# Expert result rows through DRAM, the third matrix one chunk later, other routing products and a first norm by column

## Chip, core and metric

One core of one Trainium2 chip. The metric is the device time of one execution in microseconds, lower is better; the median of several runs is compared. The kernel runs as one program with one instruction stream per engine: TensorE (PE) for matmuls and transposes, ScalarE (ACT), VectorE (DVE), GpSimd (POOL), and SyncE (SP), which issues most transfers. Semaphores order the streams.

## What is computed

A batch of 512 tokens of width 1024 passes two dense layers (norm, attention and pooling mixer, gated output, feed-forward), then a second block (three attention branches, gates, output), then a mixture of experts and a last norm. All in fp32. The diff touches the start (norm and first projection) and the experts:

```
def hier_moe(xn, w_group, b_group, w_sub, b_sub, w1, w3, w2):
    gp = softmax(t @ w_group + b_group);  g_w, g_sel = top_k(gp, 1)      # 4 groups
    sl = (t @ w_sub[g_sel]) + b_sub;      top_p, top_e = top_k(softmax(sl), 2)
    expert_id = g_sel * 4 + top_e                                          # 16 experts
    for e in range(16):
        hid = silu(t @ w1[e]) * (t @ w3[e])
        out = out + combine[:, e:e+1] * (hid @ w2[e])
...
h = h + hier_moe(rmsnorm(h, g_ffn), ...);   return rmsnorm(h, g_final)
```

w1 and w3 are 1024 x 512, w2 is 512 x 1024 for each expert.

## The kernel before

An fp32 product is made of three products in a rounded form, fp32r: hi x hi, lo x hi, hi x lo (`product`, L790 to L792). So each operand is split: ACT copies it rounded into a hi tile (`whi`, `nThi`, `xghi`, `hthi`), DVE subtracts that from the original (`wlo`, `nTlo`, `xglo`, `htlo`). Weights come in units of 1 MB, two transfers of 512 KB each on SP's queue, into `raw` (a ring of three) and, for the experts, also `rawx` (three). A hi or lo unit is 128 x 2048.

Start: SP loads the four token tiles of `x`, then units. Each tile's norm is one DVE instruction with the gain row; that row is made by turning the gains on TensorE (L1040), copying them, storing them to `gain_rows` in DRAM and loading them back broadcast (POOL). TensorE turns the normed tiles (`turn_tile`, L812), ACT and DVE make `nThi` and `nTlo`, and the first projection ("q") begins; tiles 2 and 3 are turned in its first half.

Experts. Routing: for each token tile 24 products with 20 columns (the router weights move, the tokens stand still). DVE picks a group and two experts; matmuls with a triangular matrix (`tri`) and with ones count members before each token (L1274, L1276) and in all (L1281). Every token is listed under its two experts, each expert's list is cut into chunks of 128 slots, and a DVE calculation gives each token its two places (`spot`). In this run 16 chunks are used; `CHUNKS` = 24 is the bound. For chunk i, `one_hots` compares slot numbers to places (`hot`), 4 fp32 matmuls with `idw` give row number and weight of each slot (`slot_ids`, L1302), DVE makes `gid`, POOL gathers the 128 normed rows from `xn_rows` in DRAM by an indirect transfer into `xg` (L680, after a small product `ahead`, L678), TensorE turns them (`turn_rows`, L1311) and ACT and DVE split them.

A chunk uses six units: two each of w1 and w3 (`into`, 48 products in four parts) and w2 (`outof`). Order of TensorE in chunk i: `into` of the first two units, `slot_ids(i+1)`, `into` of the other two, `scatter` of chunk i-1 (16 matmuls by the turned one-hots `hotT`, L1336 and L1337, which add that chunk's weighted rows to all tokens through DVE, L2675), `turn_hidden` (L1344), `turn_rows(i+1)`, `outof(i)`: 12 fp32r products with unit 4, and unit 5 unsplit in fp32 (L1363). The loop runs chunks 1 to 14; chunk 0 and 15 stand outside. After the last scatter, DVE and ACT norm each tile and SP stores it (L578). Banks of PSUM, semaphores and the order of each engine's program, written by hand, set what runs beside what.

Of the kernel before, what the change touches and what calls it, by code (L numbers as in the profile page):

```python
# [7 lines left out]
F32 = mybir.dt.float32  # L8
# [94 lines left out]
SCATTER = (4, 6, 7, 2, 3, 5, 0, 1)  # L103

# [8 lines left out]
def host_constants():  # L113
# [32 lines left out]
    return {"c_tokens": pos + 1.0, "c_rowid": tiles(pos + 1.0)[:, :, 0], "c_before": before, "c_slots": np.arange(P, dtype=np.float32), "c_steps": steps,  # L146
# [4 lines left out]
def build(nc, A, out):  # L151
    with ExitStack() as ctx:
# [110 lines left out]
        msg = at(10, "msg", [P, HID2])  # L263

        hthi = at(12, "hthi", [P, 2, P], F32R)
        htwhole = at(13, "htwhole", [P, 2, P])
        htlo = at(14, "htlo", [P, 2, P], F32R)
        yhi = at(16, "yhi", [P, D], F32R)
        ylo = at(20, "ylo", [P, D], F32R)
        wr = at(20, "wr", [P, KT, ROUTES])  # L270
        wrhi = at(21, "wrhi", [P, KT, ROUTES], F32R)
        wrlo = at(22, "wrlo", [P, KT, ROUTES], F32R)
        route_b = at(23, "route_b", [P, ROUTES])
        og = at(24, "og", [P, D])
# [4 lines left out]
        idw = at(29, "idw", [P, TOK, CHUNKS, 2])  # L279
# [5 lines left out]
        spot = at(32.25, "spot", [P, 2 * TOK])  # L285
        ch = at(32.5, "ch", [P, 4, EXPERTS])
        tri16 = at(33, "tri16", [P, EXPERTS, EXPERTS])
        hot = at(34, "hot", [P, TOK, P])
        tokrow = at(36, "tokrow", [P, SEQ])
# [5 lines left out]

        sinfo = at(39.765625, "sinfo", [P, 2, 2])
        rank4 = at(39.796875, "rank4", [P, 4])
        least = at(39.875, "least", [P, EXPERTS])
# [3 lines left out]
        hotT = at(44, "hotT", [P, SEQ], F32R)  # L302
        rawx = [at(46 + 8 * n, f"rawx{n}", [P, UNIT]) for n in range(3)]
        def raw_of(U, j):

            return raw[:, (U + j) % RING, :] if j < 3 else rawx[j - 3][:, :]

        def parts(U, j):

            if j < 3:  # L310
                return whi[:, (U + j) % RING, :], wlo[:, (U + j) % RING, :]
            both = (nThi, nTlo)[j - 3]
            return tuple(both[:, k:k + 4, :].rearrange("p k n -> p (k n)") for k in (0, 4))
# [81 lines left out]
        y_hi = sem("y_hi_done")  # L395
        s_rawx = [sem(f"rawx{n}_full") for n in range(3)]
        s_xn = sem("routed_rows_stored")
        weights_set = sem("slot_weights_set")
        s_xg = sem("rows_gathered")
        gid_done = sem("row_numbers_done")  # L400
        slot_info = sem("slot_info_moved")
        hott_done = sem("turned_hot_done")
# [70 lines left out]
        gain_rows = nc.dram_tensor("gain_rows", (56, P), F32, kind="Internal").ap()  # L473
        xn_rows = nc.dram_tensor("xn_rows", (SEQ, D), F32, kind="Internal").ap()
# [4 lines left out]
        def _(sp):  # L479
# [30 lines left out]
            for t in range(TOK):  # L510
                sp.dma_start(x[:, t, :], A["x"][0, t * P:t * P + P, :]).then_inc(s_x[t], 16)
# [33 lines left out]
            def expert_of(i):  # L545
                return sp.value_load(ids[0:1, i:i + 1] if isinstance(i, int) else ids[0:1, bass.ds(i, 1)],
                                     min_val=0, max_val=EXPERTS - 1)

            def next_units(i, after):
                e = expert_of(after)  # L550
                for j in range(5):
                    sp.wait_ge(split_done, u + 5 * i + j + 1)
                    expert_unit(j, e)

            def whole_unit(i):

                e = expert_of(i)
                sp.wait_ge(y_hi, 2 * i)
                expert_unit(5, e)

# [4 lines left out]
            for j in range(3):  # L565
                sp.wait_ge(split_done, u + j - 2)
                expert_unit(j, 0)
            sp.wait_ge(placed, 1)
# [14 lines left out]
        def _(pool):  # L583
# [13 lines left out]
            pool.wait_ge(gain_turned, 1)  # L597
            rows(gain_rows[:, :], junk[0:56, 0:P], s_gain_out)
            rows(countw[:, :, :], A["c_count"][:, 0:16].partition_broadcast(P), s_const)
            rows(lamc[:, :, :], A["c_lam"].partition_broadcast(P), s_const)  # L600
            pool.wait_ge(s_gain_out, 16)
            gain_row(0, 0)
            for l in range(LAYERS):
# [10 lines left out]
                rows(prow[:, :], A["pool_scale"][l, 0:512].partition_broadcast(P), s_prow)  # L614
                pool.wait_ge(prow_used, 2 * l + 1)
# [3 lines left out]
                gain_row(0, 2 * l + 1)  # L619
                if l == LAYERS - 1:  # L620
# [45 lines left out]
            rows(tokrow[:, :], A["c_tokens"].partition_broadcast(P), s_tables)  # L666
            pool.memset(ones[:, :], 1.0).then_inc(ones_done, 1)
            for t in range(TOK):
                pool.wait_ge(xn_done, TOK * (2 * LAYERS + 1) + t + 1)
                rows(xn_rows[t * P:t * P + P, :], xnl[2][:, t, :], s_xn)  # L670
            pool.wait_ge(ones_done, 1)
            pool.wait_ge(s_xn, 16 * TOK)

            def gather(i):
# [4 lines left out]
                pool.drain()  # L679
                pool.indirect_dma_start(out=xg[:, :], out_offset=None, in_=xn_rows[:, :],  # L680
                                        in_offset=bass.IndirectOffsetOnAxis(ap=gid[:, 0:1], axis=0)).then_inc(s_xg, 16)

            gather(0)
# [3 lines left out]
            with pool.Fori(0, last) as i:  # L687
                gather(i + 1)

# [89 lines left out]
        def _(pe):  # L779
# [146 lines left out]
            def late_turns(m):  # L926


                def hook(half, j):
                    if half == 0 and j < 2:  # L930
# [93 lines left out]
            def pool_product(l, half):  # L1024
# [12 lines left out]

            pe.wait_ge(s_first, 16 * 2)
            take(0)
            nc.tensor.transpose(bank[0][0:56, 0:P], gcol[:, 0:7, :].rearrange("p n k -> p (n k)"), ident[:, :])\  # L1040
                .then_inc(bank_full[0], 1)
            for t in range(2):
                turn_tile(0, t, 0)
# [204 lines left out]
            def route(t):  # L1248
# [3 lines left out]
                for half in range(2):  # L1252
                    wait_left(half, t)
                for k in range(KT):
                    at_ = slice(t * P, t * P + P)
                    last = product(bank[t][:, 0:ROUTES], nThi[:, k, at_], nTlo[:, k, at_], wrhi[:, k, :], wrlo[:, k, :],
                                   k == 0, k == KT - 1)
                last.then_inc(bank_full[t], 1)

# [3 lines left out]
            route(1)  # L1263
            turn_tile(2 * LAYERS + 1, 3, 4)
            route(2)
            route(3)


            pe.wait_ge(member, 1)
            pe.wait_ge(s_tables, 16 * 5)  # L1270
            pe.wait_ge(ones_done, 1)
            members = ep[:, 2, :, :].rearrange("p t e -> p (t e)")
            take(0)
            nc.tensor.matmul(bank[0][:, 0:TOK * EXPERTS], tri[:, :], members, start=True, stop=False)  # L1274
            for t in range(1, TOK):
                last = nc.tensor.matmul(bank[0][:, t * EXPERTS:TOK * EXPERTS], ones[:, :],  # L1276
                                        members[:, 0:(TOK - t) * EXPERTS], start=False, stop=t == TOK - 1)
            last.then_inc(bank_full[0], 1)
            take(1)
            for t in range(TOK):  # L1280
                last = nc.tensor.matmul(bank[1][:, 0:EXPERTS], ones[:, :], members[:, t * EXPERTS:(t + 1) * EXPERTS],  # L1281
                                        start=t == 0, stop=t == TOK - 1)
            last.then_inc(bank_full[1], 1)
# [7 lines left out]
            def use(i, first, later):  # L1291

                return first if isinstance(i, int) else later

# [1477 lines left out]
```

## Time and profile before

| | |
|---|---|
| median of 3 runs | 2830.13 us (2826.76 to 2833.77) |
| the profiled execution's own time | 2828.69 us |
| its span in the profile | 2826.8 us |
| mean granted TensorE clock | 0.97 |
| busy: TensorE, DVE, ACT, POOL | 95%, 55%, 37%, 3% |
| moved by DMA | 315.03 MB, mean 111 GB/s |

The span runs from the first to the last instruction that the profile shows; the rest of the time lies around it. A granted clock of 1.0 is 2.4 GHz, 0.5 is 1.2 GHz. A busy TensorE may be running at either.

### The profile page before, as it was taken

How to read it: one execution, taken by the hardware profiler on the slowest of the kernel's cores; microseconds unless marked ns; L12 is line 12 of the kernel's file. 1: busy time of each engine (PE TensorE's matmuls, PEld its weight loads, DVE VectorE, ACT ScalarE, POOL GpSimd, SP SyncE). 2: the span in 40 equal slices, each digit the busy share in tenths (PEclk: the TensorE clock that was granted, in tenths of full speed). 3: DMA queues.
4: the chain of work that ended last, by engine and by line, in shares of the span. 5: the costliest groups of instructions: out<-in, count | busy, mean ns of one | idle time of the engine just before them, and what ended most of it. 6: DMA issues, size and time to landing. Idle time of an engine off the chain costs nothing.

```text
span 2826.8 us, 33224 instructions
## 1 busy us (share of the span) xinstructions
PE 2680.3 (95%) x12325; PEld 2188.2 (77%) x12325; DVE 1541.1 (55%) x2506; ACT 1058.3 (37%) x1734; POOL 94.3 (3%) x138
## 2 busy tenths in 40 slices
PE   6999999999999999999999999999999995999997
PEld 5777887888877778888888786788777885777775
DVE  4545654444464456634444545566544444788886
ACT  4454332222244543432222343333333222555553
POOL 1000000000000000000000000200000010000110
PEclk9999999999999999999999899999999996899999
DMA  5211323232322113333232213112012242677782
GB/s 171 84 63 55 108 90 109 89 101 92 102 77 75 60 67 108 120 129 104 89 104 78 75 60 105 60 61 74 31 64 97 86 145 102 234 261 271 268 288 98
DMA packets 150792, 315.03 MB, mean 111 GB/s; under 512 B 12131, under 2 KB 59363, under 8 KB 150177
## 3 DMA queue, kind: packets, MB, share of 16 engines
q1 hardware_dynamic: 142496, 287.62, 30.1%
q0 software_dynamic: 8192, 26.01, 2.9%
q8 instruction: 67, 1.10, 0.2%
q14 instruction: 37, 0.30, 0.0%
HBM read 306.19 MB, written 6.32 MB: 111 GB/s over the span
## 4 chain that ended last, share of the span: by engine, by line
PE 76%; issue 14%; DVE 5%; ACT 4%; DMA 1%; POOLq 0%; POOL 0%; DVEq 0%; ACTq 0%
PE bank L790 22%; PE bank L792 22%; PE bank L791 21%; PE bank L1120 2%; DVE wlo L1871 2%; PE bank L1147 2%; ACT whi L1397 1%; PE bank L945 1%; PE bank L969 1%; PE bank L812 1%; PE bank L1134 1%; ACT p L1673 1%; PE bank L873 0%; PE bank L1159 0%; PE bank L956 0%
## 5 line engine op out<-in xcount | busy, mean ns | idle before, releaser
L1871 DVE TENSOR_TENSOR wlo<-raw,whi 128x2048 fp32r<-128x2048 f32 (+2 forms) x177 | 399.4, 2259 | 553.3 <-ACT whi L1397 552.8
L790 PE MATMUL bank<-whi,nThi 128*128 128x512 f32 (+1 forms) x1408 | 586.2, 416 | 3.5 <-DVE wlo L1871 2.2
L1397 ACT ACTIVATE whi<-raw 128x2048 fp32r<-128x2048 f32 (+2 forms) x177 | 333.5, 1886 | 602.1 <-PE bank L792 596.6
L792 PE MATMUL bank<-whi,nTlo 128*128 128x512 f32 (+1 forms) x1408 | 557.1, 396 | 0.0
L791 PE MATMUL bank<-wlo,nThi 128*128 128x512 f32 (+1 forms) x1408 | 555.3, 394 | 0.0
L790 PE MATMUL bank<-nThi,whi 128*128 128x512 f32 x864 | 341.8, 396 | 0.7 <-DVE nTlo L1896 0.7
L792 PE MATMUL bank<-nThi,wlo 128*128 128x512 f32 x864 | 338.4, 392 | 0.0
L791 PE MATMUL bank<-nTlo,whi 128*128 128x512 f32 x864 | 338.2, 391 | 0.0
L790 PEld LDWEIGHTS bank<-whi,nThi 128*128 128x128 f32 x1408 | 279.8, 199 | 74.6 <-issue 24.6
L792 PEld LDWEIGHTS bank<-whi,nTlo 128*128 128x128 f32 x1408 | 279.1, 198 | 56.8
L791 PEld LDWEIGHTS bank<-wlo,nThi 128*128 128x128 f32 x1408 | 280.8, 199 | 46.2
L790 PEld LDWEIGHTS bank<-nThi,whi 128*128 128x128 f32 x864 | 163.5, 189 | 35.3 <-issue 1.5
L792 PEld LDWEIGHTS bank<-nThi,wlo 128*128 128x128 f32 x864 | 163.3, 189 | 34.4
L791 PEld LDWEIGHTS bank<-nTlo,whi 128*128 128x128 f32 x864 | 163.4, 189 | 33.7
L790 PE MATMUL bank<-whi,hhi 128*128 128x512 f32 x352 | 138.9, 395 | 11.0 <-issue 11.0
L1926 DVE TENSOR_TENSOR x<-bank,x 128x512 f32<-128x512 f32 x176 | 115.6, 687 | 54.0 <-PE bank L792 52.9
L2499 DVE TENSOR_TENSOR wlo<-raw,whi 128x2048 fp32r<-128x2048 f32 x48 | 110.0, 2292 | 60.6 <-ACT whi L1774 60.6
L791 PE MATMUL bank<-wlo,hhi 128*128 128x512 f32 x352 | 138.4, 393 | 0.0
L792 PE MATMUL bank<-whi,hlo 128*128 128x512 f32 x352 | 138.3, 393 | 0.0
L1774 ACT ACTIVATE whi<-raw 128x2048 fp32r<-128x2048 f32 x48 | 92.0, 1917 | 80.9 <-PE bank L792 80.9
L1912 DVE TENSOR_TENSOR hf<-bank,sg 128x512 f32<-128x512 f32 x44 | 30.4, 692 | 132.3 <-PE bank L792 132.3
L790 PEld LDWEIGHTS bank<-whi,hhi 128*128 128x128 f32 x352 | 67.1, 191 | 25.8 <-issue 11.8
(406 smaller groups left out, 3917.3 us busy)
## 6 DMA issues: line engine op xcount, KB each, us to landing
raw<-in_w_in SPq DMA_DIRECT2D x144, 512.0 KB, 4.5
rawx<-in_w SPq DMA_DIRECT2D x96, 512.0 KB, 4.9
raw<-in_w SPq DMA_DIRECT2D x96, 512.0 KB, 6.0
raw<-in_w_ffn_in SPq DMA_DIRECT2D x88, 512.0 KB, 4.4
raw<-in_w_ffn_out SPq DMA_DIRECT2D x44, 512.0 KB, 3.9
raw<-in_w_out SPq DMA_DIRECT2D x24, 512.0 KB, 4.5
raw<-in_w_gate SPq DMA_DIRECT2D x24, 512.0 KB, 4.3
raw<-in_w_branch SPq DMA_DIRECT2D x12, 512.0 KB, 4.6
```

What stands on the lines that cost most here:

```text
L790: nc.tensor.matmul(o, lh, rh, start=first, stop=False)
L791: nc.tensor.matmul(o, lh, rl, start=False, stop=False)
L792: return nc.tensor.matmul(o, ll, rh, start=False, stop=last)
L812: last = nc.tensor.transpose(bank[b][:, k * P:k * P + P], src[:, t, f:f + P], ident[:, :])
L1120: last = nc.tensor.matmul(bank[b][:, a * w:a * w + w], queries(kind, h0 + a * heads_by(kind), i), keys2(kind, h0 + a * heads_by(kind), k0, ...
L1147: last = nc.tensor.matmul(bank[7][:, a * vw:a * vw + vw], pt2[:, a * w + kb * P:a * w + kb * P + P], values_of(kind, h0 + a * heads_by(kin ...
L1397: return nc.scalar.activation(whi[:, s, 0:width], raw[:, s, 0:width], ACT.Copy)
L1774: nc.scalar.activation(parts(STATIC_UNITS, j)[0], raw_of(STATIC_UNITS, j), ACT.Copy).then_inc(hi_done, 1)
L1871: return v.tensor_tensor(wlo[:, s, 0:width], raw[:, s, 0:width], whi[:, s, 0:width].bitcast(F32), ALU.subtract)
L1912: v.tensor_tensor(hf[:, j, :], bank[2 + j][:, :], sg[:, j, :], ALU.mult)\
L1926: v.tensor_tensor(xs, bank[b][:, :], xs, ALU.add).then_inc(bank_free[b], 1)
L2499: v.tensor_tensor(lo, raw_of(STATIC_UNITS, j), hi.bitcast(F32), ALU.subtract).then_inc(split_done, 1)
```

## The change

Start: SP loads x0, the first unit, x1 to x3, then further units. The first norm has no gain row; the gain is applied per column when the turned tile is copied (`first_hi`, `first_lo`). Tiles are turned by halves; the gains go to DRAM later, for the other norms.

Routing: the router weights stand still as 40 columns (lo and hi side by side, `wrboth`), the tokens move in 128 columns, 16 matmuls a tile; the result is copied and turned back (`turn_route`), and its two halves are added. Counts come from five fp32r matmuls. The weights of the two experts are computed later, and a gather of row 0 is issued ahead of chunk 0's.

Experts: no scatter. ACT copies a chunk's result from PSUM to `ysb` and stores it to `y_rows` in DRAM (3072 x 1024; rows 1024 and up are set first, by four transfers of 2 MB in layer 0). At the end POOL gathers two rows for each token (8 indirect transfers of 512 KB), and DVE adds them with their weights. Both w2 units are split (24 fp32r products), and `outof(i-1)` runs in chunk i.

```
@@ SP @@
-            for t in range(TOK):
-                sp.dma_start(x[:, t, :], ...).then_inc(s_x[t], 16)
             for l in range(LAYERS):
-                for parts in units_before_groups(l):
+                for n, parts in enumerate(units_before_groups(l)):
+                    for t in {(0, 0): (0,), (0, 1): (1, 2, 3)}.get((l, n), ()):
+                        sp.dma_start(x[:, t, :], ...).then_inc(s_x[t], 16)
                     unit(parts)
...
-            next_units(0, 1)
+            first_units(1)
             with sp.Fori(1, last) as i:
-                next_units(i, i + 1)
-                whole_unit(i)
-            whole_unit(last)
+                first_units(i + 1)
+                last_units(i)
+            last_units(last)
@@ POOL @@
+                if l == 0:
+                    for r in range(2 * SEQ, CHUNKS * P, SEQ):
+                        rows(y_rows[r:r + SEQ, :], A["x"][0], s_yset)
...
+            gather_rows()
+            pool.wait_ge(s_xg, 16)
             gather(0)
...
+            pool.wait_ge(s_y, 16 * last + 32)
+            pool.tensor_tensor(ahead[:, 0:1], ones[:, 0:1], ones[:, 0:1], ALU.mult)
+            pool.drain()
+            for t in range(TOK):
+                for k in range(2):
+                    pool.indirect_dma_start(out=yfin[:, 2 * t + k, :], out_offset=None, in_=y_rows[:, :],
...
@@ PE: routing @@
-                    last = product(bank[t][:, 0:ROUTES], nThi[:, k, at_], nTlo[:, k, at_], wrhi[:, k, :], wrlo[:, k, :], ...)
+                    nc.tensor.matmul(bank[t][0:2 * ROUTES, 0:P], wrboth[:, k, 0:2 * ROUTES], nThi[:, k, at_], ...)
+                for k in range(KT):
+                    last = nc.tensor.matmul(bank[t][0:2 * ROUTES, 0:P], wrboth[:, k, ROUTES:3 * ROUTES], nTlo[:, k, at_], ...)
@@ PE: a chunk @@
             def chunk(i, more_follow=True):
                 into(i, 0)
-                into(i, 1)
                 if more_follow:
-                    slot_ids(i + 1, use(i, 1, 2 * i))
-                into(i, 2)
-                into(i, 3)
+                    slot_ids(i + 1)
+                for j in range(1, 4):
+                    into(i, j)
+                if more_follow:
+                    turn_rows(i + 1)
                 if not isinstance(i, int):
-                    scatter(i, ...)
+                    outof(i - 1)
                 turn_hidden(i)
-                if more_follow:
-                    turn_rows(i + 1, use(i, 1, 2 * i + 1))
-                outof(i)
...
-            scatter(last_chunk + 1, lambda b: 2 * last_chunk + 1)
+            outof(last_chunk, True)
@@ ACT: a chunk @@
+            def results(i):
+                act.wait_ge(s_y, 16 * (i + 1))
+                for b in (6, 7):
+                    full(b, i + 1)
+                    nc.scalar.activation(ysb[:, (b - 6) * 512:(b - 6) * 512 + 512], bank[b][:, :], ACT.Copy)...
+                act.wait_ge(bank_free[7], u[7] + i + 1)
+                act.dma_start(y_rows[at_, :], ysb[:, :]).then_inc(s_y, 16)
@@ DVE @@
+                if m == 0:
+                    v.tensor_scalar(xnl[0][:, t, :], x[:, t, :], stat[:, 2, t:t + 1], None, ALU.mult).then_inc(xn_done, 1)
...
             def chunk(i, more_follow=True):
-                    split_expert(i + 1, 0)
-                    row_numbers(use(i, 2, 2 * i + 1))
-                    split_expert(i + 1, 1)
-                    split_expert(i + 1, 2)
+                    row_numbers(i + 1)
+                if not first:
+                    split_expert(i - 1, 5)
+                if more_follow:
+                    for j in range(3):
+                        split_expert(i + 1, j)
...
+            def add_results(t):
+                dve.wait_ge(s_yfin[t], 16 * 2)
+                for k in range(2):
+                    ins = v.scalar_tensor_tensor(out=x[:, t, :], in0=yfin[:, 2 * t + k, :], scalar=each(14 + k, 1)[:, t, :],
+                                                 in1=x[:, t, :], op0=ALU.mult, op1=ALU.add)
```

In TensorE's loop body before, this stands behind the products with the fourth unit (`nThi` is that unit's hi part):

```order
L792 MATMUL bank<-nThi,xglo 128x512
L1289 REGISTER_ALU x2
L1336 MATMUL bank<-yhi,hotT 128x512
L1337 MATMUL bank<-ylo,hotT 128x512
...
L1344 MATMUL bank<-ident,mh 128x128 x4
L1307 REGISTER_ALU
L1311 MATMUL bank<-ident,xg 128x128 x8
L1289 REGISTER_ALU
L1350 REGISTER_ALU
L1289 REGISTER_ALU
L790 MATMUL bank<-nTlo,hthi 128x512
```

In the same place after the change (`more` holds the sixth unit's parts, `nTlo` the fifth's):

```order
L818 MATMUL bank<-nThi,xglo 128x512
L1343 ISA
L1347 MATMUL bank<-ident,xg 128x128 x8
L1329 REGISTER_ALU
L1376 ISA
L1329 REGISTER_ALU
L816 MATMUL bank<-nTlo,hthi 128x512
...
L818 MATMUL bank<-more,htlo 128x512
L1369 MATMUL bank<-ident,mh 128x128 x4
```

The scatter is gone, the gathered rows are turned straight behind the fourth unit, the third matrix of the chunk before comes behind them, and this chunk's hidden rows are turned last.

ACT's loop body before, behind the copy of the fourth unit's hi part:

```order
L1774 ACTIVATE nThi<-rawx 128x2048
L1810 REGISTER_ALU
L1829 ACTIVATE htwhole<-bank 128x256
L1830 ACTIVATE hthi<-bank 128x256
L1816 ACTIVATE xghi<-bank 128x512 x2
L1773 REGISTER_ALU
L1774 ACTIVATE nTlo<-rawx 128x2048
L1810 REGISTER_ALU
L1838 ACTIVATE yhi<-bank,sinfo 128x512 x2
```

The same stretch of ACT's loop body after:

```order
L1864 ACTIVATE xghi<-bank 128x512 x2
L1810 ISA
L1813 ACTIVATE nThi<-rawx 128x2048
L1812 REGISTER_ALU
L1813 ACTIVATE nTlo<-rawx 128x2048
...
L1872 ACTIVATE ysb<-bank 128x512
L1858 REGISTER_ALU
L1872 ACTIVATE ysb<-bank 128x512
L1876 ISA
L1876 DMA y_rows<-ysb 128x1024
L1858 REGISTER_ALU
L1895 ACTIVATE hthi<-bank 128x512
```

ACT now issues a transfer itself, and the copy of the hidden rows (`hthi`) stands behind the result copies and that transfer.

POOL's program at its end after the change (before, it ends with the loop's branch):

```order
L689 TENSOR_TENSOR ahead<-ones 128x1
L694 DMA xg<-xn_rows,gid 128x1024
L704 REGISTER_ALU
L704 COMPARE_AND_BRANCH
L707 ISA
L708 TENSOR_TENSOR ahead<-ones 128x1
L712 DMA yfin<-y_rows,spoti 128x1024 x8
```

The eight gathers stand behind the loop and a wait for all stores of results.

## Rows read from the trace of the kernel before

**Rows 1.** Page, part 1: busy us (share of the span) and instructions, TensorE

```profile
PE 2680.3 (95%) x12325; PEld 2188.2 (77%) x12325; DVE 1541.1 (55%) x2506; ACT 1058.3 (37%) x1734; POOL 94.3 (3%) x138
```

**Rows 2.** Page, part 4: the chain that ended last, by engine

```profile
PE 76%; issue 14%; DVE 5%; ACT 4%; DMA 1%; POOLq 0%; POOL 0%; DVEq 0%; ACTq 0%
```

**Rows 3.** Windows: us; PE, PEld, DVE, ACT, POOL busy; clock, DMA share, GB/s

```profile
2390.00:2441.10 51.10, 33.37 (x128) 26.00 (x128) 23.48 (x23) 18.12 (x17) 3.91 (x4) 0.73 0.67 239
2441.10:2718.20 277.10, 259.68 (x1146) 202.28 (x1146) 232.69 (x265) 144.14 (x133) 26.21 (x22) 0.99 0.78 270
...
2790.00:2827.00 37.00, 21.41 (x87) 15.62 (x85) 18.38 (x29) 9.58 (x18) 0.00 (x0) 0.86 0.18 72
```

**Rows 4.** Timeline of TensorE: start, us, form; first products of chunks 1 and 15

```profile
2434.49 0.79 PE L790 MATMUL bank<-whi,xghi 128*128 128x512 f32 x1
...
2785.43 0.79 PE L790 MATMUL bank<-whi,xghi 128*128 128x512 f32 x1
```

**Rows 5.** Timeline of TensorE: first products with units 0 and 1 [idle before]

```profile
27.37 0.76 PE L790 MATMUL bank<-whi,nThi 128*128 128x512 f32 x1 [1.20 <-DVE nTlo L1896]
...
44.43 0.50 PE L790 MATMUL bank<-whi,nThi 128*128 128x512 f32 x1 [2.19 <-DVE wlo L1871]
```

**Rows 6.** Timeline of ACT: the first weight split

```profile
16.83 1.89 ACT L1397 ACTIVATE whi<-raw 128x2048 fp32r<-128x2048 f32 x1
```

**Rows 7.** Timeline of TensorE from the routes of tile 2 to chunk 0

```profile
2357.28 0.37 PE L790 MATMUL bank<-wrhi,nThi 128*128 128x20 f32 x1
...
2367.31 0.37 PE L792 MATMUL bank<-wrhi,nTlo 128*128 128x20 f32 x1
...
2374.12 1.87 PE L1281 MATMUL bank<-ep,ones 128*128 128x16 f32 x8
2382.99 1.83 PE L1302 MATMUL bank<-idw,hot 128*128 128x2 f32 x8 [7.01 <-issue]
2402.01 1.97 PE L1311 MATMUL bank<-ident,xg 128*128 128x128 f32 x8 [17.18 <-DMA xg<-xn_rows,gid]
2405.45 0.77 PE L790 MATMUL bank<-whi,xghi 128*128 128x512 f32 x1 [1.46 <-DVE xglo L2666]
```

**Rows 8.** Windows: routing, loads before chunk 0, and after one gather wait

```profile
2361.00:2390.00 29.00, 12.11 (x56) 11.84 (x55) 15.65 (x61) 4.39 (x5) 0.54 (x1) 0.50 0.02 3
2390.00:2402.00 12.00, 0.00 (x0) 0.00 (x0) 1.36 (x1) 0.00 (x0) 1.64 (x2) 0.50 1.00 393
2500.00:2508.00 8.00, 5.99 (x24) 4.89 (x23) 7.64 (x11) 1.97 (x5) 0.00 (x0) 0.79 0.46 184
```

**Rows 9.** Timeline of POOL: the first gather and one in the loop

```profile
2394.59 1.02 POOL L680 DMA_INDIRECT xg<-xn_rows,gid  x1 [8.64 <-issue]
...
2443.45 2.19 POOL L680 DMA_INDIRECT xg<-xn_rows,gid  x1 [0.85 <-issue]
```

**Rows 10.** Timeline of TensorE: a scatter's first and last product, the turn behind

```profile
2496.05 0.39 PE L1336 MATMUL bank<-yhi,hotT 128*128 128x512 f32 x1
...
2499.45 0.39 PE L1337 MATMUL bank<-ylo,hotT 128*128 128x512 f32 x1
...
2502.33 1.76 PE L1311 MATMUL bank<-ident,xg 128*128 128x128 f32 x8 [2.01 <-DMA xg<-xn_rows,gid]
```

**Rows 11.** Line L680 (the gathers): from issue to landing

```profile
DMA to landing us min/median/max: 5.2/9.1/9.5
```

**Rows 12.** Groups by form, 2441.1 to 2718.2: count, busy and mean ns, idle before

```profile
L2499 DVE TENSOR_TENSOR wlo<-raw,whi 128x2048 fp32r<-128x2048 f32 x34 | 77.9, 2293 | 37.2 <-ACT whi L1774 37.2
L1774 ACT ACTIVATE whi<-raw 128x2048 fp32r<-128x2048 f32 x34 | 65.2, 1917 | 46.1 <-PE bank L792 46.1
...
L1311 PE MATMUL bank<-ident,xg 128*128 128x128 f32 x88 | 14.1, 309 | 17.4 <-DMA xg<-xn_rows,gid 17.4
```

**Rows 13.** Timeline of SP's queue: six transfers of weights

```profile
2518.46 7.06 SPq L543 DMA_DIRECT2D raw<-in_w  x6
```

**Rows 14.** Timeline of SP's queue: the four output tiles

```profile
2816.89 7.14 SPq L578 DMA_DIRECT2D out<-x  x4
```

More of the change, by code:

```diff
@@ L929, in hook @@
                 def hook(half, j):
-                    if half == 0 and j < 2:
+                    if m == 0 and half == 0:
+                        for t, part in (((2, 0),), ((3, 0),), ((0, 1), (1, 1)), ((2, 1), (3, 1)))[j]:
+                            turn_first(t, part)
+                    elif half == 0 and j < 2:
                         turn_tile(m, 2 + j, 4)
@@ L1036, in pool_product, with turn_first @@
                 c.full(3, c.uses[3])
+            def turn_first(t, half):
+                pe.wait_ge(xn_done, t + 1)
+                turn_half(xnl[0], t, half, 4 + t, 0)
             pe.wait_ge(s_first, 16 * 2)
[L1039 to L1043, printed above, removed]
+            take(7)
+            nc.tensor.transpose(bank[7][0:56, 0:P], gcol[:, 0:7, :].rearrange("p n k -> p (n k)"), ident[:, :])\
+                .then_inc(bank_full[7], 1)
+            turn_first(0, 0)
+            turn_first(1, 0)
             for l in range(LAYERS):
@@ L1263, in _ @@
             route(1)
+            turn_route(0)
             turn_tile(2 * LAYERS + 1, 3, 4)
+            turn_route(1)
             route(2)
+            turn_route(2)
             route(3)
+            turn_route(3)
             pe.wait_ge(member, 1)
-            pe.wait_ge(s_tables, 16 * 5)
-            pe.wait_ge(ones_done, 1)
-            members = ep[:, 2, :, :].rearrange("p t e -> p (t e)")
             take(0)
[L1274 to L1277, printed above, removed]
+            for t in range(TOK + 1):
+                last = nc.tensor.matmul(bank[0][:, 0:(TOK + 1) * EXPERTS], (onesr if t else trir)[:, :],
+                                        memb[:, TOK - t:2 * TOK + 1 - t, :].rearrange("p t e -> p (t e)"),
+                                        start=t == 0, stop=t == TOK)
             last.then_inc(bank_full[0], 1)
[L1279 to L1283, printed above, removed]
             place["uses", "moe"] = list(c.uses)
@@ L1635, in _ @@
                             behind(l, name, 0, j)
+                        if not l:
+                            split_to(c.unit + 2)
                         if name == ("q", 0):
@@ L1799, in _ @@
             nc.scalar.activation(rt[:, 1, :, :], rt[:, 0, :, :], ACT.Exp).then_inc(raised, 1)
-            split_expert(0, 3, (bank_full[3], place["route", 3][1]))
+            split_expert(0, 3, (bank_full[3], place["routed", 3][1]))
             act.wait_ge(shifted, 3)
             nc.scalar.activation(rt[:, 9, :, 0:1], rt[:, 8, :, 0:1], ACT.Exp).then_inc(raised, 1)
-            split_expert(0, 4)
-            def use(i, first, later):
-                return first if isinstance(i, int) else later
@@ L1832, in chunk @@
-                if more_follow:
-                    rows_hi(use(i, 2, 2 * i + 2))
-                    split_expert(i + 1, 4, (first_half, F + 3 * i + 3))
-                act.wait_ge(slot_info, i + 1)
-                for b in (6, 7):
-                    full(b, use(i, 1, 2 * i + 1))
-                    nc.scalar.activation(yhi[:, (b - 6) * 512:(b - 6) * 512 + 512], bank[b][:, :], ACT.Identity,
-                                         scale=sinfo[:, 0, 1:2]).then_inc(y_hi, 1)
-            rows_hi(1)
+                    split_expert(i + 1, 2, (first_half, F + (2 if first else 3 * i + 1)))
@@ new lines, in chunk @@
+                    rows_hi(i + 1)
+                    split_expert(i + 1, 3, (bank_full[1], u[1] + i + 1))
+                split_expert(i, 4, None if first else (first_half, F + 3 * i + 2))
+                if not first:
+                    results(i - 1)
+                full(4, i + 1)
+                nc.scalar.activation(hthi[:, :, :].rearrange("p k n -> p (k n)"), bank[4][:, :], ACT.Copy)\
+                    .then_inc(ht_hi, 1)
+            act.wait_ge(s_yset, 16 * (CHUNKS * P // SEQ - 2))
@@ L1842, in _ @@
+            act.drain().then_inc(s_y, 16)
+            rows_hi(0)
             chunk(0)
@@ L2213, in _ @@
                             behind(l, name, 0, j)
+                        if not l:
+                            split_to(c.unit + 2)
                         if name == ("q", 0):
```

425 lines of the change are left out of this document (224 added, 201 removed).

## The prediction

> **What bounds the kernel now.** I read the page first: TensorE is busy 95% of the span [rows 1], and the chain that ended last is TensorE for 76% and "issue" for 14% [rows 2]. So the dense layers and the second block, up to about 2347 us, could gain only where TensorE waits or its clock is low; the change touches one such place there, the start. Then I cut the part that the change rewrites into windows [rows 3]: the transition into the expert chunks (2390 to 2441) has TensorE busy 33 of 51 us, the loop itself 94% of its time at clock 0.99, and the end (2790 to 2827) 21 of 37 us. In the loop the first products of chunks 1 and 15 start at 2434.49 and 2785.43 [rows 4]: 14 chunks of **25.07 us**. The transfers of the loop have share 0.78 and 270 GB/s [rows 3], that is 346 GB/s while the DMA engines work.
>
> **1. The start, -8 us (-5 to -11).** Before, the first product starts at 27.37 and the second unit's at 44.43 after an idle of 2.19 [rows 5]. The weight split waits behind four squares on ACT (the split's ACT half starts only at 16.83 [rows 6]), the norms behind the gain row that goes through DRAM. After the change x0 and unit 0 land first, the split comes behind one square, the gain no longer goes through DRAM before the first norm, and only tiles 0 and 1 by halves stand ahead of the first product. I put it at 15 us: an estimate of table load, square, split (1.9 and 2.3) and turn in a row. Not all of the 12 us arrives: the first unit's 48 products use about 14 us at mixed clock, then unit 1 must have been split, and its split stands in ACT's program behind all sixteen gain copies and in DVE's behind the same sixteen subtractions. I let half 1 start near 36 instead of 44.43, so 8. If unit 1 is later, 5 remain; if both move fully, 11.
>
> **2. Routing, from the first route product to chunk 0's first product, -22 us (-11 to -25).**
> (a) Of the route products of tiles 2 and 3, 48 run from 2357.28 to 2367.31 at 0.213 each [rows 7], which is the half clock [rows 8]; TensorE had been occupied without a pause, with 20-column products. Now a tile takes 16 products of 128 columns. Eight transposes of 128 columns took 1.97 at half clock [rows 7], about 0.21 each, so I take 0.12 at the full one, an estimate. Four tiles: 64 x 0.12 = 7.7 against 24 x 0.11 + 72 x 0.213 = 18.0 (tile 0 still had the full clock, half of 0.213); behind the last tile come a copy, a turn and a second add, about 1.5 (estimate). That is -8.8, and I take -8.5; if the half clock stays, 64 x 0.21 + 1.5 leaves -3.
> (b) Member counts: 8 of the fp32 products alone take 1.87 [rows 7], the other eight stand ahead of them; five fp32r ones of 80 columns remain: -2.3. (c) Two count operations fewer and the weights moved behind the first gather: -1.9. (d) The slot products, eight fp32 passes in 1.83 [rows 7], become four, and one DVE hop goes: -1.3.
> (e) The first gather starts at 2394.59 after 8.64 us of "issue"; in the loop it is 0.85 [rows 9]. Something happens once there. The change issues a gather of row 0 before any row number is needed, and POOL and DVE both wait for it: -8.5, hidden behind the routing arithmetic that ends near 2383. If the 8.64 belongs to something else that stands there, nothing is saved and 14 is left of the 22.
>
> **3. Chunk 0, -9.3 us (-7 to -11).** It took 29.04 (2405.45 [rows 7] to 2434.49 [rows 4]). It now issues no third matrix: 48 products x 0.2267 (16 products between 2496.05 and 2499.45, 15 gaps in 3.40 [rows 10]) = 10.9, some 2.3 for the half clock after the gather, 0.45 slot products, a gather wait of 2.4 (below), 0.9 turn, 0.45 turn of hidden; 2 us more go where chunk 1 begins at half clock: 19.7.
>
> **4. Chunks 1 to 14, -37 us (-62 to -8).** TensorE loses 16 scatter products (3.6 us) and the fp32 products, and gains fp32r ones: 48 x 0.2267 = 10.88, slot products 0.45, row turn 0.92, third matrix 24 x 0.2267 = 5.44, hidden turn 0.45: **18.1 us**. It is not the chunk: row numbers are now asked for after the first unit and the rows are needed after the fourth. The gather is a chain: slot products 0.45, gid 0.3, POOL's small product and 0.85 of issue, then 9.1 to landing [rows 11], with the hops between them 11.0. TensorE covers 0.45 + 36 x 0.2267 = 8.6 of it, so it waits about **2.4 us** in every chunk (before: 17.4 us in 11 chunks, 1.6 each [rows 12]). When slot products start is set by the one-hots: third matrix, then ACT's result copies and the store's issue (0 to 1.18 us, by 7.06 for six on SP [rows 13]), hthi 0.6, htlo 0.7, one-hots 0.69: 2.75 to 3.75 after the chunk's first product; I take 3.05. Then T = 3.05 + 11.0 + 0.92 + 5.44 + 0.45 = **20.9 us**, ends 20.6 and 21.6.
> To this comes the clock. The wait of 2.01 before 2502.33 [rows 10] was followed by 0.79 granted over the next 8 us [rows 8], a loss of 8 x 0.21 = 1.7; the loop as a whole has 0.99 [rows 3], so the shorter waits cost nothing. 2.4 lies beyond 2.01, so I charge 1.5 a chunk, nearly the full loss: **T = 22.4**, 14 x (22.4 - 25.07) = -37.4.
> DVE: six subtractions of 2.29 [rows 12] and about 3.1 of small ones, 16.8; ACT: six copies of 1.92 [rows 12] and about 4, 15.4: both lie beside. DMA: six units of 1.05 MB, 0.52 gathered, 0.52 stored: 7.34 MB, at the 346 GB/s of the busy loop 21.2 us, just under T: a cover that is nearly used up. At the 393 GB/s reached from 2390 to 2402 [rows 8] it is 18.7.
>
> **5. The end, +12.8 us (+8 to +21).** From chunk 15's first product [rows 4] it took 41.4 to the span's end at 2826.8. Now: first two matrices 10.9, third matrix of chunk 14 5.4, turn 0.5, 2.3 until htlo, third matrix of chunk 15 with its split 7.1 (26.2); copy and store with landing 3.9 (30.1); POOL's small product 1.05; eight gathers of 0.52 MB: the first lands after 5.2 (the quickest of the trace's gathers [rows 11]), each next 1.33 later at 393 GB/s [rows 8] (45.6); two adds 2.6, square 1.6, norm and store 4.5 (54.2; the four stores before cost 7.14 together [rows 14]). Before, adds of a tile and its scatter went two by two. If POOL takes 2.19 for each gather as in the loop [rows 9], +21; with 1.02 as at 2394.59 [rows 9], transfers set it.
> The trace has no run of eight gathers in a row. The Trainium skill, "DMA: Bandwidth & Descriptors", section "Anatomy of one DMA", puts a transfer from GpSimd at about 2.0 us plus its bytes over 436 GB/s; by it the eight would take 2.0 + 8 x 1.2 = 11.6 instead of my 14.5, and the sum would be 2.9 lower. The quickest gather here, 5.2 with its share of one transfer at 1.2, does not agree with so small a fixed part.
>
> **6. Presetting 8 MB of result rows, 0 us (0 to +8).** Four DRAM-to-DRAM transfers of 2 MB in layer 0, a stage that TensorE sets, not the transfers [rows 2]. The ring of three units covers; without that cover a unit comes up to 8 us late once (2 MB at 270 GB/s).
>
> **Sum** against the profiled execution's own 2828.69: -8 - 22 - 9.3 - 37.4 + 12.8 = -63.9, 2764.8; the median of the runs lies 1.4 above that execution: **2766 us**. In the rivals T alone changes, and the other terms stay at -26.5.
>
> **Rivals.** *Full clock held:* waits of 2.4 that do not cost the clock; for it: the loop's waits of 1.6 left the clock at 0.99 [rows 3]. T = 20.9: -58.4 - 26.5, **2745**.
> *The gather lands later:* the loop's transfers are denser by a third, and gather and unit loads share DMA engines; landings already spread from 5.2 to 9.5 [rows 11]. With 2 us more, wait 4.4 and the full clock loss, T = 24.5: -8 - 26.5, **2796**. The Trainium skill, same page, section "Issuing engines are not separate DMA queues", says that transfers of all engines interleave on the same 16 DMA engines; what it makes of time here is just this rival.
> *Transfers set the chunk (slower side):* if 7.34 MB go at the transition's 239 GB/s [rows 3] because units 4 and 5 queue on SP behind four of the next chunk and lulls stay, T = 30.7: +78.8 - 26.5, **2882**. At the loop's mean of 270 it is 27.2 and 2833. It decides from T = 26.96, i.e. below 272 GB/s. Against it: 346 while busy, and 393 from 2390 to 2402 [rows 8].
> *The loop's change gives nothing* (wait moves from scatter to gather, T = 25): **2803**.
>
> **How the numbers follow.** Forecast (T 21.8 to 23.2) 0.52; full clock 0.17; later gather or nothing gained 0.25; transfers 0.06. The range reaches from a held clock with a good end (2735) to T = 25 (2803); outside it 0.15 to 0.2. This kernel's runs (2826.76 to 2833.77) tell a change from none at about 0.3%, 8.5 us. Faster by more needs T below 26.4: 0.93; within 0.02; slower 0.05.
>
> **What would show it.** Right: a first product near 15 us; no 8.64 before chunk 0's gather; chunks of 22.4 with TensorE waiting some 2.4 before the row turn and a lower clock after it; DMA share above 0.9; the end near 54 us behind chunk 15's first product. Wrong: chunks above 24 (gather past 10 us, or products waiting for a split), chunks under 21 (clock held), an end over 60.

## The result and the profile after

The median is 2820.84 us over 7 runs, against 2833.77 for the kernel before on the same chip; the ratio is 0.9963 (95% interval 0.9951 to 0.9974). The change gains 0.4%, where 2.3% was forecast: 2820.84 lies above the range of 2735 to 2803. The span of the profiled execution is 2819.4, 7.4 less than before.

The page says at once that TensorE lost work and gained waiting: 65 us less busy than in [rows 1] in a span only 7.4 us shorter, and a smaller share of the chain than in [rows 2].

```profile
PE 2615.2 (93%) x12030; PEld 2142.5 (76%) x12030; DVE 1486.1 (53%) x2352; ACT 1085.5 (39%) x1762; POOL 131.7 (5%) x151
...
PE 72%; issue 15%; DVE 6%; ACT 4%; DMA 2%; POOLq 1%; POOL 0%; SPq 0%; ACTq 0%; DVEq 0%
```

TensorE's timeline at the places of [rows 4, 5, 7] (start, us, form, idle before): first products with units 0 and 1, the gathered rows' turn for chunk 0, and the first products of chunks 0, 1 and 15.

```profile
15.48 0.77 PE L816 MATMUL bank<-whi,nThi 128*128 128x512 f32 x1 [0.26 <-DVE nTlo L2267]
...
37.08 0.79 PE L816 MATMUL bank<-whi,nThi 128*128 128x512 f32 x1 [5.95 <-DVE wlo L1932]
...
2386.09 1.97 PE L1347 MATMUL bank<-ident,xg 128*128 128x128 f32 x8 [17.44 <-DMA xg<-xn_rows,gid]
2389.52 0.77 PE L816 MATMUL bank<-whi,xghi 128*128 128x512 f32 x1 [1.46 <-DVE xglo L2751]
...
2407.72 0.79 PE L816 MATMUL bank<-whi,xghi 128*128 128x512 f32 x1 [0.72 <-DVE xglo L2751]
...
2761.79 0.48 PE L816 MATMUL bank<-whi,xghi 128*128 128x512 f32 x1
```

Set against before, stage by stage:

| stage | forecast us | measured us | from |
|---|---|---|---|
| start, at unit 1 | -8 | -7.4 | 44.43 to 37.08 |
| lost again ahead of the routing | 0 | +7.8 | the routing begins 0.4 later than before |
| routing to chunk 0 | -22 | -16.3 | -15.9 at chunk 0's first product |
| chunk 0 | -9.3 | -10.8 | 29.04 to 18.20 |
| chunks 1 to 14 | -37.4 | +3.1 | 25.07 to 25.29 each |
| end, from chunk 15 | +12.8 | +16.2 | 41.4 to 57.6 |

So the loop is the place where most of the forecast was lost. GpSimd's timeline in it, and VectorE's beside it:

```profile
2489.80 2.23 POOL L689 TENSOR_TENSOR ahead<-ones 128x1 f32<-128x1 f32 x1 [20.73 <-DVE gid L2726]
2492.86 2.15 POOL L694 DMA_INDIRECT xg<-xn_rows,gid  x1 [0.84 <-issue]
```

```profile
2489.56 0.16 DVE L2726 TENSOR_SCALAR gid<-bank 128x1 int32<-128x1 f32 x1 [0.77 <-PE bank L1339]
2489.69 2.29 DVE L2600 TENSOR_TENSOR more<-rawx,more 128x2048 fp32r<-128x2048 f32 x1
2491.89 2.28 DVE L2600 TENSOR_TENSOR wlo<-raw,whi 128x2048 fp32r<-128x2048 f32 x1
```

The one-column product `ahead` takes as long as VectorE's subtraction of unit 5 (`more`), which now starts right behind the row numbers (`gid`). TensorE's slot products and the turn of the rows in the same chunk, its waits in the loop (total, times, longest), and the windows that answer to [rows 3, 8] (columns as there):

```profile
2488.92 0.60 PE L1339 MATMUL bank<-idr,hot 128*128 128x2 f32 x4
...
2502.65 1.97 PE L1347 MATMUL bank<-ident,xg 128*128 128x128 f32 x8 [4.83 <-DMA xg<-xn_rows,gid]
```

```profile
PE bank L1347 <- DMA xg<-xn_rows,gid: 61.2, 14, 5.5
```

```profile
2405.00:2756.00 351.00, 286.47 (x1209) 231.27 (x1210) 239.17 (x170) 200.44 (x165) 61.31 (x28) 0.90 0.81 287
2502.00:2510.00 8.00, 7.35 (x30) 6.32 (x31) 3.68 (x3) 4.88 (x5) 0.00 (x0) 0.79 0.60 241
```

TensorE waits 4.4 us a chunk for the rows (61.2 in 14; 2.4 were forecast), and the clock of the loop falls from 0.99 to 0.90; after the wait of 4.83 that ended at 2502.65 it is 0.79 over 8 us.

### The profile page after: what moved, and what is told of

Read it like the earlier page. It is cut to its first block, busy times and chain, and to the rows that moved or that the text cites. A ratio compares the mean times of both kernels' runs of the same rounds, so it can differ in the third digit from the quotient of the medians.

```text
span 2819.4 us, 32379 instructions
## 1 busy us (share of the span) xinstructions
PE 2615.2 (93%) x12030; PEld 2142.5 (76%) x12030; DVE 1486.1 (53%) x2352; ACT 1085.5 (39%) x1762; POOL 131.7 (5%) x151
## 4 chain that ended last, share of the span: by engine, by line
PE 72%; issue 15%; DVE 6%; ACT 4%; DMA 2%; POOLq 1%; POOL 0%; SPq 0%; ACTq 0%; DVEq 0%
PE bank L816 21%; PE bank L818 20%; PE bank L817 20%; PE bank L1154 2%; DVE wlo L1932 2%; ACT whi L1419 2%; PE bank L1181 2%; PE bank L974 1%; POOLq L690 1%; PE bank L998 1%; DMA raw<-in_w_out 1%; PE bank L838 1%; PE bank L1168 1%; DMA x<-in_x 1%; ACT p L1712 1%
## 5 line engine op out<-in xcount | busy, mean ns | idle before, releaser
L1347 PE MATMUL bank<-ident,xg 128*128 128x128 f32 x128 | 27.4, 383 | 78.6 <-DMA xg<-xn_rows,gid 78.6
```

## The experiments

Kernels that start from the changed one. T is the mean time of a chunk over chunks 1 to 14, from turn of hidden rows to turn of hidden rows; for the changed kernel it is 25.4. Ratios are against the kernel before on the same chip. Its medians on the chips used were 2829.88 to 2833.77, so a difference of a few us between runs of different chips says little by itself, and the traces are set beside it.

### 1. VectorE lets the small product go first

```
+                pool.tensor_tensor(ahead[:, 0:1], ...).then_inc(ahead_done, 1)
...
                     row_numbers(i + 1)
+                    dve.wait_ge(ahead_done, i + 2)
                 if not first:
                     split_expert(i - 1, 5)
```

> One edit to the changed kernel: VectorE waits, after the row numbers, until GpSimd's small product is done before it starts the subtraction of unit 5. Theory A: that subtraction holds GpSimd up; the small product took 2.23 us in the loop instead of 0.19, so the rows come 2.04 later and TensorE waits 4.6 instead of 2.6. Then the small product is short again, a chunk takes 25.3 - 2.0 = 23.3 us (the wait stays above 2 us, so the clock still drops) and the time is about 2793. Rival B: the rows land when the transfers let them, whatever GpSimd's small product takes: chunks of 25.3, 2821.

Measured: 2770.88 us, ratio 0.9783 (0.9767 to 0.9799), T 21.8. Its GpSimd, its VectorE and its loop window:

```profile
2498.85 0.19 POOL L690 TENSOR_TENSOR ahead<-ones 128x1 f32<-128x1 f32 x1 [19.34 <-DVE gid L2727]
2499.90 2.42 POOL L695 DMA_INDIRECT xg<-xn_rows,gid  x1 [0.85 <-issue]
```

```profile
2499.20 2.29 DVE L2601 TENSOR_TENSOR more<-rawx,more 128x2048 fp32r<-128x2048 f32 x1 [0.42 <-POOL ahead L690]
```

```profile
2405.00:2650.00 245.00, 219.32 (x984) 176.64 (x984) 193.87 (x140) 163.97 (x136) 28.82 (x22) 0.96 0.94 341
```

A wait of 0.42 us on VectorE in a chunk gives 50 us in all. The small product is short again. Theory A's cause holds and rival B falls, but the gain expected was too small: T falls by 3.6 and not by 2.0. TensorE's waits for the rows fall from 61.2 to 28.5 us in 14 chunks, 2.3 a chunk, and the clock of the loop rises to 0.96, where I had let it stay low.

### 2. VectorE waits until the gather is issued, by a drain

```
                 gather_rows()
+                pool.drain().then_inc(asked, 1)
...
                     row_numbers(i + 1)
+                    dve.wait_ge(asked, i + 2)
```

> As the first run, but VectorE waits until GpSimd has issued the whole gather (a drain behind it counts). Theory A: small product 0.19 and gather 1.0 instead of 2.23 and 2.15, the chain is 3.2 us shorter, TensorE's wait falls to about 1.4, below the 2.0 at which the clock was seen to drop, which gives 1.5 more: chunks of 20.6 to 21.2 us, about 2761. Rival B: 2821. Rival C: VectorE, held back by some 3 us a chunk, makes TensorE wait for a split instead: chunks of 23 to 25, 2790 to 2815.

Measured: 2821.79 us, ratio 0.9972 (0.9958 to 0.9986), T 25.2. The time is rival B's, the cause is rival C's, stronger than its 2790 to 2815. The gather takes 0.96 on GpSimd and lands after 6.6 instead of 9.3 (medians), and TensorE waits for no row in the loop any more, so B is out. But the drain behind the gather lasts about as long as the gather's landing, so VectorE stands still, and TensorE waits for `mh`:

```profile
2496.22 2.29 DVE L2602 TENSOR_TENSOR more<-rawx,more 128x2048 fp32r<-128x2048 f32 x1 [7.82 <-POOLq L693]
```

```profile
PE bank L1371 <- DVE mh L2770: 41.2, 14, 3.1
```

### 3. TensorE kept busy in the wait

```
             def turn_rows(i):
+                if not isinstance(i, int) or i:
+                    free(2, i)
+                    for _ in range(16):
+                        nc.tensor.matmul(bank[2][:, :], onesr[:, :], hot[...], start=True, stop=True)
                 pe.wait_ge(s_xg, 16 * (i + 2))
```

> One edit to the changed kernel: ahead of the wait for the gathered rows TensorE runs 16 products of 512 columns whose result is overwritten (3.6 us, inside a wait of 4.6). Theory: the half clock behind the wait costs 1.5 to 1.7 us a chunk of its own; the clock then stays at 1.00, the row turn takes 1.16 instead of 1.97, chunks of 23.7, about 2799. Rival: what is lost behind the wait is not the clock but the transfers that crowd there; chunks stay at 25.3, 2821.

Measured: 2805.68 us, ratio 0.9902 (0.9885 to 0.992), T 24.2. The clock of the loop is 0.99, the turn takes 1.16 again:

```profile
2405.00:2756.00 351.00, 329.40 (x1520) 268.30 (x1519) 247.07 (x176) 209.47 (x175) 61.32 (x28) 0.99 0.82 294
```

So the half clock behind the waits costs 1.2 us a chunk, less than the 1.5 that I charged, and the rival falls. By subtraction, the other 3.3 us between this T and the 20.9 that the prediction gives for a full clock are left for rows that come late.

### 4. The preset spread over four places

```
-                if l == 0:
-                    for r in range(2 * SEQ, CHUNKS * P, SEQ):
-                        rows(y_rows[r:r + SEQ, :], A["x"][0], s_yset)
+                set_rows(2 * l)
...
                 gain_row(0 if l + 1 < LAYERS else 1, 2 * l + 2)
+                set_rows(2 * l + 1)
```

> One edit to the changed kernel: the four transfers of 2 MB that preset the result rows stand in four places of layers 0 and 1, not in a row in layer 0. Theory: in a row they held up the weights of the output projection (median landing 26.7 us) and cost 7.9 us; apart they hide, 2813. Rival: each of them holds up a unit where it stands and the cost stays, 2819 to 2823.

`set_rows` is one of the four transfers. Measured: 2812.57 us, ratio 0.9927 (0.9908 to 0.9945); 8.3 less than the changed kernel. In this profile the routing begins at 2340.0 in place of 2346.7. That start varies by itself: it lies at 2344.4 to 2346.7 in six profiles with the preset in a row but at 2335.0 in run 6's, and at 2338.5 to 2340.1 in the four with the preset spread. TensorE's waits are the surer sign. Issues of the changed kernel and of this one from 320 to 370 us (count, KB, us to landing), and behind the first the changed kernel's waits of TensorE from 300 to 400 us, of which this run has none:

```profile
raw<-in_w_out SPq DMA_DIRECT2D x8, 512.0 KB, 26.7
...
y_rows<-in_x POOLq DMA_DIRECT2D x4, 19.7
```

```profile
PE bank L816 <- DVE wlo L1932: 3.6, 1, 3.6
PE bank L816 <- ACT gate L1591: 2.3, 1, 2.3
```

```profile
raw<-in_w_out SPq DMA_DIRECT2D x8, 512.0 KB, 6.1
...
y_rows<-in_x POOLq DMA_DIRECT2D x1, 9.8
```

### 5. As 2, with a memset in place of the drain

```
                 gather_rows()
+                pool.memset(behind_[:, :], 0.0).then_inc(asked, 1)
...
                     row_numbers(i + 1)
+                    dve.wait_ge(asked, i + 2)
```

> As the second run, but what VectorE waits for is a one-column memset behind the gather on GpSimd, not a drain (the drain there took 7.8 us and was VectorE's wait). Theory A: small product 0.19, gather 1.0, landing 6.6 to 7.6 as in the second run; the chain is some 9 us and TensorE covers 8.6, so its wait is under 1 us and the clock holds: chunks of 19.5 to 20.5 us, set by TensorE (18.1) and the transfers (7.34 MB at 346 to 393 GB/s, 18.7 to 21.2): about 2745. Rival: VectorE's 2.2 us later start makes TensorE wait for mh or a split; chunks of 21 to 22, 2760 to 2775.

Measured: 2741.16 us, ratio 0.9688 (0.9668 to 0.9707), T 19.8. Small product 0.19, gather 0.96; TensorE's waits for rows come to 1.4 us in all, and what is left are 10.1 us for the one-hots:

```profile
PE bank L1342 <- DVE hot L2723: 10.1, 13, 1.1
PE bank L1350 <- DMA xg<-xn_rows,gid: 1.4, 4, 0.5
```

Theory A holds. Both instructions of GpSimd were held up, and with both free the loop is below what I forecast for it.

### 6. The rows asked for earlier

```
-                into(i, 0)
-                if more_follow:
-                    slot_ids(i + 1)
-                for j in range(1, 4):
+                for j in range(4):
                     into(i, j)
                 if more_follow:
                     turn_rows(i + 1)
+                    slot_ids(i + 2)
```

VectorE's one-hots and row numbers move with it, and GpSimd issues one gather more.

> The changed kernel with the slot products of chunk i+2 right behind the row turn of chunk i+1 (one-hots, row numbers and one more gather moved with them), so the gather has the third matrix, the hidden turn and all four units ahead of it: 16.8 us against a chain of 11 to 13. Theory: the gather's latency is the whole of what was lost in the loop; TensorE's wait goes, the clock holds at 1.00 and a chunk takes 18.7 to 21.2, set by TensorE (18.1) or the transfers: 2735 to 2765 (middle 2750). Rival, transfers set the chunk: without the waits they crowd, weights come late, chunks of 22 or more, over 2770.

Measured: 2719.46 us, ratio 0.9613 (0.9593 to 0.9634), T 18.5, faster than the 2735 to 2765 expected. TensorE never waits in this window, and the transfers run without a gap:

```profile
2405.00:2650.00 245.00, 245.00 (x1189) 206.55 (x1188) 224.36 (x164) 194.32 (x162) 15.33 (x28) 1.00 1.00 396
```

In the window a chunk takes 18.2 us. TensorE's work in it was put at 18.1, so TensorE sets it, and the DMA engines, at share 1.00, have nothing left either. The gather's latency was what the loop had lost. No stall by transfers comes before that, so the rival on the slower side falls too. The row numbers are followed here by the subtraction of the gathered rows, which has one operand in PSUM, and GpSimd isn't held:

```profile
2484.88 0.15 DVE L2727 TENSOR_SCALAR gid<-bank 128x1 int32<-128x1 f32 x1
2484.94 1.28 DVE L2752 TENSOR_TENSOR xglo<-bank,xghi 128x512 fp32r<-128x512 f32 x2
```

```profile
2485.11 0.19 POOL L689 TENSOR_TENSOR ahead<-ones 128x1 f32<-128x1 f32 x1 [16.20 <-DVE gid L2727]
2486.14 0.96 POOL L694 DMA_INDIRECT xg<-xn_rows,gid  x1 [0.83 <-issue]
```

### 7. The small product warmed as well

```
+            pool.tensor_tensor(ahead[:, 0:1], ones[:, 0:1], ones[:, 0:1], ALU.mult)
+            pool.drain()
             gather_rows()
             pool.wait_ge(s_xg, 16)
             gather(0)
```

> One edit to the changed kernel: the small product and its drain are issued once ahead of the gather of row 0 too. Theory: the 8.9 us of issue ahead of chunk 0's gather belong to the first small product and drain of GpSimd, not to the first gather; moved under the routing they go, first product of chunk 0 some 8 us earlier, 2813. Rival: they belong to something else that happens there (what VectorE or the weight loads do then): 2821.

Measured: 2810.45 us, ratio 0.9924 (0.99 to 0.9948), 10.4 less than the changed kernel. In the profiles the stretch from the first route product to chunk 0's first product falls from 42.8 to 31.9. GpSimd in the changed kernel (the gather of row 0, chunk 0's small product and gather), then here:

```profile
2355.68 1.03 POOL L694 DMA_INDIRECT xg<-xn_rows,gid  x1 [3.21 <-DMA xn_rows<-xn_routed]
2369.06 0.58 POOL L689 TENSOR_TENSOR ahead<-ones 128x1 f32<-128x1 f32 x1 [12.35 <-DVE gid L2726]
2378.54 0.99 POOL L694 DMA_INDIRECT xg<-xn_rows,gid  x1 [8.90 <-issue]
```

```profile
2362.82 1.02 POOL L694 DMA_INDIRECT xg<-xn_rows,gid  x1 [8.91 <-issue]
2367.83 0.58 POOL L689 TENSOR_TENSOR ahead<-ones 128x1 f32<-128x1 f32 x1 [3.99 <-DVE gid L2728]
2369.27 0.99 POOL L694 DMA_INDIRECT xg<-xn_rows,gid  x1 [0.86 <-issue]
```

The 8.9 us follow the first small product and drain, wherever they stand, and not the first gather. What GpSimd does in them stays open.

### 8. Runs 4, 6 and 7 together

> The rows asked for early (as in e6), the preset spread (as in the fourth run) and the small product warmed (as in e7), in one kernel. If the three add up: e6's time less 8.3 (measured) and less what e7 gives (0 to 8): about 2735. Rival: with the gathers off TensorE's path the small product's 8.9 us are covered for chunks 1 on but not for chunk 0, and what the spread preset wins is as measured alone: e6 less 8.

Measured: 2702.12 us, ratio 0.9547 (0.9528 to 0.9567), T 18.4; 17.3 less than run 6, where 4 and 7 alone gave 8.3 and 10.4. They add up, nearly; the 2735 expected had started from the 2750 expected of run 6. No other version that adds both result rows has a lower median.

### 9 and 10. What sets the end

```
-                for k in range(2):
+                for k in range(1):
                     ins = v.scalar_tensor_tensor(out=x[:, t, :], in0=yfin[:, 2 * t + k, :], ...
```

> The kernel of e8 with the second of the two result rows of each token not added (its gathers stay), which leaves part of the sum out. It asks what sets the end. Theory: behind the first landing VectorE does, at 3.9 us a tile (two adds and the last norm), not the eight gathers at 1.25 us each; without four adds of 1.3 us the stretch from the last hidden turn of chunk 14 to the end falls from 58.1 to about 54, the time by 4 to 5 us. Rival, the prediction's way: the last gather's landing sets it, then only the last add of 1.3 us goes: 56.8.

Measured: 2700.75 us, ratio 0.9543 (0.9509 to 0.9577); the times overlap those of run 8, but in the profiles the stretch from the hidden turn of chunk 14 to the end falls from 58.1 to 54.0, as the theory says and not to the rival's 56.8. VectorE sets the end.

```
-                if not first:
+                if not first and more_follow:
                     results(i - 1)
                 full(4, i + 1)
                 nc.scalar.activation(hthi[...], bank[4][:, :], ACT.Copy).then_inc(ht_hi, 1)
+                if not more_follow:
+                    results(i - 1)
```

> The kernel of e8 with the copy of chunk 15's hidden rows ahead of chunk 14's result copies on ScalarE. TensorE waits 2.37 us for htlo there; the result copy and store issue that stand ahead of hthi take about 1.3 of them. Theory: the wait falls to about 1.1 to 1.5, the end by about 1 us, the clock behind it holds (0.66 in the five us behind it now), about 1.5 more: 2699 to 2700. Rival: the store of chunk 14's results, now later, or its bank holds something up: no change, 2702.

Measured: 2704.6 us, ratio 0.9555 (0.9526 to 0.9585); the stretch is 58.0. The wait for `htlo` is 1.92 in place of 2.37, but the last split (`more`) starts 2.8 us behind the hidden turn and no longer 1.9, as the result copies now stand ahead of it. There is no gain: the rival's outcome, though not by the store or the bank that it named.

## Why the prediction was wrong

**The step that failed is the chain of the gather in part 4**: "POOL's small product and 0.85 of issue, then 9.1 to landing". The sum of 11.0 leaves 0.3 for the small product and the hops between the engines, so the product stands in it at about the 0.19 us that it took before. In the changed loop it takes 2.23. In the chunk shown above, the chain from the slot products' start to the rows' turn is 13.7 us long, 2.7 more than forecast, and 2.0 of these are the small product's. The gather's own landing hardly moved: 9.3 us in the median, 9.1 before.

Before, VectorE waited 0.17 us for ScalarE between the row numbers and its next subtraction, and GpSimd started first, as VectorE's and GpSimd's timelines of the kernel before show:

```profile
2518.40 0.15 DVE L2650 TENSOR_SCALAR gid<-sinfo 128x1 int32<-128x1 f32 x1
2518.73 2.29 DVE L2499 TENSOR_TENSOR wlo<-raw,whi 128x2048 fp32r<-128x2048 f32 x1 [0.17 <-ACT whi L1774]
```

```profile
2518.64 0.19 POOL L678 TENSOR_TENSOR ahead<-ones 128x1 f32<-128x1 f32 x1 [23.70 <-DVE gid L2650]
```

The change puts a subtraction that waits for nothing there. Part 4 counted VectorE's time and let it "lie beside"; it did not ask what runs next to the small product. Chunk 0 of the changed kernel, in which no unit 5 is subtracted, shows the difference within one run: VectorE waits there, the small product is short, and TensorE's turn of the rows at 2402.82 waits for nothing.

```profile
2394.95 0.18 POOL L689 TENSOR_TENSOR ahead<-ones 128x1 f32<-128x1 f32 x1 [14.80 <-DVE gid L2726]
```

```profile
2396.37 2.29 DVE L2600 TENSOR_TENSOR wlo<-raw,whi 128x2048 fp32r<-128x2048 f32 x1 [1.51 <-ACT whi L1813]
```

Run 1 gives GpSimd the start back and 50 us with it; run 5 does so for the gather too and gives 80.

The order of VectorE's program was in front of me, and so was a rule. The Trainium skill, "SBUF — State Buffer", section "Who interferes with whom", says that a VectorE instruction with two SBUF inputs contends with a GpSimd instruction that reads SBUF, and that the one which starts first blocks the other for its whole length. The rows agree: 2.23 behind a subtraction of 2.29 with both inputs in SBUF, 0.19 behind one with an input in PSUM (run 6). I had read the 2.19 of the gather [rows 9] as a price, and it was a lock: in the changed loop the gather of 2492.86 ends at 2495.01, 0.84 behind the end of the second subtraction beside it, and with VectorE held back (run 5) it takes 0.96.

**The clock** (1.5 a chunk): the mechanism was right, and the loop's 0.90 shows it; run 3 sizes it at 1.2 with waits of 4.4.

**Wait of 2.4, T of 20.9 at full clock**: run 1, with the small product at 0.19, comes to 21.8 at clock 0.96 and waits of 2.0 on the mean (28.5 us in 14). The forecast 22.4 was for that case and is 0.6 too high.

**Part 6, presetting, 0**: +7.8 before the routing begins, 6.7 (start of the routing) to 8.3 (time) by run 4. That is at the upper bound of 0 to +8; the value chosen was wrong. I said that a stage which TensorE sets covers it; 8 MB in a row kept the DMA engines full (share 1.0 from 330 to 355 us), longer than the ring of three units covers, and TensorE waited 3.6 and 2.3.

**Part 2, routing -22**: -16.3. The step (e) failed: the 8.64 us did not go, since the gather was warmed and the small product with its drain, to which they belong, was not (run 7). The prediction names this case and leaves 14 for it. What came, -16.3, was better than that: a tile's 16 products took 1.1 us, 0.06 each where I put 0.12; (b) to (d) were not measured one by one.

```profile
2354.58 0.68 PE L1290 MATMUL bank<-nThi,wrboth 128*40 128x128 f32 x8
2355.09 0.64 PE L1293 MATMUL bank<-nTlo,wrboth 128*40 128x128 f32 x8
```

**Part 1, the start**: -7.4 for -8, with the first product at 15.48 (15 forecast) and half 1 at 37.08 (36). **Part 3, chunk 0**: -10.8 for -9.3, in part by luck. The terms listed add up to 19.4 and not to 19.7. The wait of 2.4 for the rows did not come, as nothing held GpSimd there; 2.39 for `mh`, which the sum does not have, came in its place, and the chunk took 18.20.

**Part 5, the end, +12.8**: +16.2, inside its bounds, but the step behind it was wrong. I let the eight gathers pace it at 1.33 each. They are issued every 1.25 us, and VectorE needs 3.9 a tile for two adds and the norm (run 9). From the first issue to the last landing (5.8 in the median) the eight take about 15.0, near the 14.5 of the sum and not 11.6. Counted from chunk 15's first product the last landing is at about 46.4 (45.6 forecast), but VectorE starts the last tile's adds only at 48.9:

```profile
2792.06 0.19 POOL L708 TENSOR_TENSOR ahead<-ones 128x1 f32<-128x1 f32 x1 [40.93 <-DMA y_rows<-ysb]
2793.13 0.96 POOL L712 DMA_INDIRECT yfin<-y_rows,spoti  x1 [0.88 <-issue]
```

```profile
2799.97 2.60 DVE L2794 SCALAR_TENSOR_TENSOR x<-yfin,rt,x 128x1024 f32<-128x1024 f32 x2 [15.57 <-DMA yfin<-y_rows,spoti]
...
2810.71 2.60 DVE L2794 SCALAR_TENSOR_TENSOR x<-yfin,rt,x 128x1024 f32<-128x1024 f32 x2
...
2815.06 1.28 DVE L2803 SCALAR_TENSOR_TENSOR x<-x,stat,og 128x1024 f32<-128x1024 f32 x1
```

Of the rivals, "the loop's change gives nothing" came nearest in number (T 25, 2803) and in place (the wait moves to the gather), but it gave no reason for the longer wait. The later gather had the rows late too (wait 4.4, T 24.5), but its cause, denser transfers, was not it, as the landing of 9.3 shows.

## What to carry to other kernels

When an edit changes what VectorE does right behind the instruction that releases GpSimd, check whether the next VectorE instruction reads two SBUF operands: here a GpSimd instruction of 0.19 us then took 2.23, as long as VectorE's, and everything that hung on it was late. A wait of 0.4 us in the right place (50 us), or asking for the rows a stage earlier (101 us), was worth more than the whole change (13 us). Bulk transfers that nobody waits for still need a place where no weights are due, and what is warmed ahead must be the very instruction that is slow the first time.

## What was not expected of the hardware

- A drain on GpSimd behind an indirect gather lasts until about the gather's landing (in run 2 VectorE's wait of 7.82 us ends 6.8 behind the gather's issue, and the gathers land after 6.6), while with a memset in its place T is 19.8 and not 25.2 (run 5).
- The transfers of the loop ran at 396 GB/s and share 1.00 for 245 us (run 6), above the 346 that I took from the busy share before.
- The gather's time to landing is shorter when GpSimd isn't held: 9.3 us with 2.15 on GpSimd (the changed kernel), 6.6 with 0.96 (run 2), 7.1 with 0.96 under transfers at share 1.00 (run 6), all medians. The hold itself is 1.2 of the 2.7 between the first two; what the rest is stays open.
